# Input projections of an mLSTM / HGRN2 trunk: a weight tile's three passes one after the other instead of interleaved

**Trace summary.** How to read it: one execution, slowest core, us unless ns; L and a number is a source line. 1 busy time by engine, 2 the same in 40 slices (tenths; PEclk the granted TensorE clock), 3 DMA queues, 4 the chain that set the end, 5 groups by cost and what they waited for, 6 DMA issues and landing times.

```text
span 3362.1 us, 54467 instructions
## 1 busy us (share of the span) xinstructions
PE 3291.8 (98%) x22096; PEld 3214.9 (96%) x22096; DVE 1797.2 (53%) x2527; ACT 1158.1 (34%) x1306; POOL 78.6 (2%) x130
## 2 busy tenths in 40 slices
PE   7999999999999999999999999998999999999998
PEld 6999998999999999999999999988999999999998
DVE  6455454555534553455666666674555445544554
ACT  4233233333223322224444444443433223222233
POOL 2000000000000000000000000000000000000000
PEclk9999999999999999999999999998999999999999
DMA  5445444555555555555544444453555555555544
GB/s 135 140 114 165 126 129 139 138 150 150 150 150 150 149 150 150 146 142 144 145 127 126 126 126 126 126 139 89 150 150 150 150 150 150 149 150 148 149 132 116
DMA packets 856557, 470.10 MB, mean 140 GB/s; under 512 B 10424, under 2 KB 846144, under 8 KB 856480
## 3 DMA queue, kind: packets, MB, share of 16 engines
q1 hardware_dynamic: 846144, 433.22, 47.2%
q0 software_dynamic: 10144, 35.74, 3.4%
q10 hardware_dynamic: 192, 0.06, 0.0%
HBM read 447.46 MB, written 21.53 MB: 139 GB/s over the span
## 4 chain that ended last, share of the span: by engine, by line
PE 91%; DVE 3%; ACT 2%; DVEq 1%; DMA 1%; issue 1%; SPq 0%; ACTq 0%; POOL 0%; POOLq 0%
PE bank L319 28%; PE bank L321 27%; PE bank L320 27%; PE bank L1509 2%; DVE w_lo L309 2%; ACT w_hi L303 1%; PE bank L1390 1%; PE bank L1560 1%; PE bank L1404 1%; DVEq L1234 1%; PE bank L1548 0%; PE bank L1384 0%; DMA out_dram<-arena 0%; DVE arena L1236 0%; DVE arena L1179 0%
## 5 line engine op out<-in xcount | busy, mean ns | idle before, releaser
L319 PE MATMUL bank<-h_hi,w_hi 128*128 128x320 f32 x4608 | 1455.5, 316 | 13.5 <-DVE w_lo L309 12.3
L321 PE MATMUL bank<-h_hi,w_lo 128*128 128x320 f32 x4608 | 1428.5, 310 | 0.0
L320 PE MATMUL bank<-h_lo,w_hi 128*128 128x320 f32 x4608 | 1428.5, 310 | 0.0
L309 DVE TENSOR_TENSOR w_lo<-raw,w_hi 128x2048 fp32r<-128x2048 f32 (+1 forms) x416 | 935.6, 2249 | 494.8 <-ACT w_hi L303 494.8
L303 ACT ACTIVATE w_hi<-raw 128x2048 fp32r<-128x2048 f32 (+1 forms) x416 | 780.0, 1875 | 760.4 <-PE bank L321 756.7
L319 PEld LDWEIGHTS bank<-h_hi,w_hi 128*128 128x128 f32 x4608 | 870.1, 189 | 27.1 <-DVE w_lo L309 16.9
L320 PEld LDWEIGHTS bank<-h_lo,w_hi 128*128 128x128 f32 x4608 | 870.3, 189 | 0.2
L321 PEld LDWEIGHTS bank<-h_hi,w_lo 128*128 128x128 f32 x4608 | 869.4, 189 | 0.0
L319 PE MATMUL bank<-g_hi,w_hi 128*128 128x320 f32 x1920 | 599.8, 312 | 13.0 <-DVE w_lo L309 6.6
L320 PE MATMUL bank<-g_lo,w_hi 128*128 128x320 f32 x1920 | 596.0, 310 | 0.0
L321 PE MATMUL bank<-g_hi,w_lo 128*128 128x320 f32 x1920 | 596.0, 310 | 0.0
(11 more groups left out here) (280 smaller groups left out, 1780.5 us busy)
## 6 DMA issues: line engine op xcount, KB each, us to landing
raw<-in_ffn_w_up_dram SPq DMA_DIRECT2D x176, 1024.0 KB, 5.7
raw<-in_ffn_w_down_dram SPq DMA_DIRECT2D x64, 1024.0 KB, 6.0
raw<-in_hgrn_w_in_dram SPq DMA_DIRECT2D x64, 1024.0 KB, 6.5
raw<-in_mlstm_w_in_dram SPq DMA_DIRECT2D x48, 1024.0 KB, 5.9
raw<-in_ffn_w_down_dram SPq DMA_DIRECT2D x32, 768.0 KB, 5.1
raw<-in_mlstm_w_out_dram SPq DMA_DIRECT2D x16, 1024.0 KB, 6.1
raw<-in_hgrn_w_out_dram SPq DMA_DIRECT2D x16, 1024.0 KB, 6.1
raw<-in_state_mlstm_C_dram POOLq DMA_DIRECT2D x8, 1024.0 KB, 8.8
```

Source lines behind the costliest of these rows:

```text
L309: dve.tensor_tensor(w_lo[:, s % 2, 0:ph.k * P], raw[:, s % ph.ring, 0:ph.k * P], w_hi[:, s % 2, 0:ph.k * P].bitcast(F32), ALU.subtract).th ...
L319: pe.matmul(out, tile_hi, hi[:, k, :], start=(k == 0), stop=False)
L320: pe.matmul(out, tile_hi, lo[:, k, :], start=False, stop=False)
L321: last = pe.matmul(out, tile_lo, hi[:, k, :], start=False, stop=(k == ph.k - 1))
```

**Old kernel.**

- median of 3 runs: 3362.74 us (3362.27 to 3363.33)
- span of the profiled execution, first to last instruction: 3362.1 us
- PE busy: 3291.8 us, 98% of the span
- VectorE, ScalarE busy: 1797.2 us (53%), 1158.1 us (34%)
- TensorE clock granted, mean: 0.988 of full speed
- bytes moved: 470.10 MB, mean 140 GB/s

**Task.**

```
layer 0:  x += mlstm_mixer(rms_norm(x));  x += swiglu_ffn(rms_norm(x))
layer 1:  x += hgrn2_mixer(rms_norm(x));  x += swiglu_ffn(rms_norm(x))
mixer:    proj = h @ w_in        (2048 x 6160 for mLSTM, 2048 x 8192 for HGRN2)
          q, k, v, gates = split(proj);  recurrence over chunks;  out = (...) @ w_out
ffn:      out = (silu(h @ w_up[:, :5632]) * (h @ w_up[:, 5632:])) @ w_down
outputs:  y of prompt and samples, and the new states C, n, m (8 heads) and S (16 heads)
```

**Patch.** The 48 tiles of M_IN and 63 of the 64 tiles of H_IN go through a new function. It first waits for `evac_done` (two tiles back) and `hi_done`, runs all 16 high x high matmuls, then all 16 with the low part of the activations, then waits for `lo_done` and runs the 16 with `w_lo`. The hook `before_k`, by which `old_states` and `old_S` put their small matmuls between the products, is called in the second of the three passes. The first tile of H_IN keeps the old function. All other phases (output projections and FFN) are unchanged.

```diff
+        def products_by_part(pe, ph, it, s, hi, lo, before_k=None):
+
+
+            n = ph.base + it * ph.per + s
+            out = bank[s % ph.banks][:, 0:T]
+            need(pe, evac_done, n - 1)
+            pe.wait_ge(hi_done, n + 1)
+            for k in range(ph.k):
+                pe.matmul(out, w_hi[:, s % 2, k * P:(k + 1) * P], hi[:, k, :], start=(k == 0), stop=False)
+            for k in range(ph.k):
+                if before_k:
+                    before_k(k)
+                pe.matmul(out, w_hi[:, s % 2, k * P:(k + 1) * P], lo[:, k, :], start=False, stop=False)
+            pe.wait_ge(lo_done, n + 1)
+            for k in range(ph.k):
+                last = pe.matmul(out, w_lo[:, s % 2, k * P:(k + 1) * P], hi[:, k, :], start=False, stop=(k == ph.k - 1))
+            last.then_inc(gemm_done, 1)
...
-                    products(pe, M_IN, it, s, h_hi, h_lo, (lambda k: old_states(it, k)) if s == 5 else None)
+                    products_by_part(pe, M_IN, it, s, h_hi, h_lo, (lambda k: old_states(it, k)) if s == 5 else None)
...
-                    products(pe, H_IN, it, s, h_hi, h_lo, between)
+                    first = s == 0 and one_back is None
+                    (products if first else products_by_part)(pe, H_IN, it, s, h_hi, h_lo, between)
```

**Forecast.** The prediction took PE, busy in 98% of the span, as the bound. Span 3362.1 - 9.0 (waits) + 0 + 0 + 13.7 (clock) = 3366.8, plus 0.6 for the runs' median, gave 3367.5 us; range 3352.5 to 3378.

**Outcome.** Change in run time: +0.39%.

The changed kernel takes 3372.18 us (median of 5, 3371.35 to 3383.3); the kernel before took 3363.26 in runs beside it (5 runs, 3362.27 to 3363.62). The ratio is 1.0039, 95% interval 1.0025 to 1.0053: slower by 0.4%. The five times lie on two levels, three near 3371.5 and two near 3383. Of a second set of six (e8), one lies on the lower level and four at 3380 to 3383; the sixth took 7713.7 us at a mean granted clock of 1.00, which is unexplained and left out of the medians. The execution profiled is one of the upper level: 3383.3 us, span 3381.8, to be set against a span of 3362.1 before.

The account below looks back on a forecast made before the run.

Parts of the forecast that it names:

- The two mechanisms: Waits for `w_lo` in H_IN go, gaining 9.0 us; PE's clock falls in M_IN's tile 5, losing 13.7 us.
- no change: Outcome class of a time between 3356.0 and 3369.5 us, given 0.44; faster had 0.25, slower 0.31.
- The 14 waits of H_IN: PE's waits for `w_lo` before tile 1 of H_IN heads vanish: 14 x 0.64 = 9.0 us gained, range 7.6 to 10.1.
- The fit: At `h5` behind H_IN's tile 1, VectorE's factors would be ready 0.11 to 0.03 us before PE arrives, so no new wait.
- The start of M_IN: The single 0.7 us wait for `w_lo` there gains nothing, since PE then waits longer at L1364: 0 us.
- The new waits and the moved hook: Three waits instead of one in 111 tiles, and small matmuls moved to the second pass: each taken as 0 us.
- In the rest of M_IN PE never waits for `w_lo`: After the 0.7 us wait at M_IN's start, no further wait for `w_lo` was seen in that phase.
- The clock: Thin stretch in M_IN's tile 5 lowers PE's clock in 6.5 of 8 heads at 2.1 us each: 13.7 us lost, ends 0 and 25.
- Clock holds: Rival: only the H_IN waits go and M_IN's clock does not fall in tile 5: 3353.7 us, chance 0.26.
- H_IN falls too: Rival: the clock also falls in 15 H_IN heads at 1.2 us, 18 us more: 3385.5 us, chance 0.11.
- A new wait at `h5` and the fall: Rival: H_IN's gain turns into a wait at `h5` and the clock falls: 3376 us, chance 0.06.
- Nothing moves: Rival: the H_IN gain is lost and the clock holds: 3362.7 us, chance 0.07.

Follow-up runs that it names:

- e8: The changed kernel measured once more, with nothing altered: median 3382.42 us, ratio 1.0051 against the kernel before.
- e1: The changed kernel, but tile 5 of each M_IN head interleaved by the old function: 3351.65 us, ratio 0.9966 against the kernel before.
- e2: The changed kernel, but tile 5's small matmuls in M_IN stand ahead of every third of its 48 products, across the passes: 3351.37 us, ratio 0.9965.
- e4: The kernel before, with the new function for tile 1 of each H_IN head alone: 3355.85 us, ratio 0.9978.
- e3: The kernel before, interleaved with one wait, but tile 5's eight groups of small matmuls in M_IN ahead of eight successive products: 3386.17 us, ratio 1.0067.
- e6: The kernel before, with the new function for tile 5 of each M_IN head alone: 3387.81 us, ratio 1.0074.
- e5: The kernel before with the new function for H_IN's tile 1 alone, and M_IN's four 64-row matmuls moved from behind tile 1 into tile 2: 3380.01 us.
- e9: The changed kernel with one useless 320-column product behind each group of small matmuls in M_IN's tile 5: 3358.86 us, ratio 0.9989 against the kernel before.

**Why the prediction was right in mechanism and short in size.**

The forecast was 3367.5 us and 3372.18 was measured, inside the range of 3352.5 to 3378. The two mechanisms were the right ones. The likeliest single outcome, no change, was not what came: the loss term was sized too small, and "slower" had 0.31.

That the number came so near is partly luck. Six of the ten executions at hand lie at 3380 to 3383, above the range, and e8's median is 3382.42; the median of the first five fell on the lower level. The terms below are read from an execution of the upper level, and there the forecast is 16 us short.

**The 14 waits of H_IN.** Forecast -9.0, measured -8.3: from the first to the last head's mark H_IN took 620.1 us before and 611.8 after, and a head 0.58 less. The forecast took 0.64 for what PE lost in front of tile 1. Here is the same stretch in the changed kernel, and what follows tile 1:

```profile
1751.47 1.16 PE L1527 MATMUL bank<-arena 128*128 128x128 f32 x8
1752.38 0.83 PE L338 MATMUL bank<-h_hi,w_hi 128*128 128x320 f32 x4
...
1759.35 0.32 DVE L1174 TENSOR_TENSOR arena<-arena 128x160 f32<-128x160 f32 x1
...
1759.81 0.41 PE L1549 MATMUL bank<-ident,arena 128*128 128x128 f32 x2
```

The eight L1509 started at 1807.98 and tile 1 at 1809.78, 1.80 us apart; now it is 0.91. PE really lost 0.89 us. The record of the last small matmul runs 0.25 us past the point at which a successor can start, and that part of a wait does not count as idle in PE's list; the weight loads' list of the kernel before has 11.6 us, 0.83 each. Of the 0.89, 0.29 comes back at `h5`: from tile 1's start to L1549 it was 1816.92 - 1809.78 = 7.14 us and is now 7.43. VectorE's chain did not move, as forecast: it ends the factors 8.20 us behind the start of the eight small matmuls (1759.67 - 1751.47), where it was 8.19. But PE, 0.89 us earlier and not 0.64, would be there 0.15 us ahead of that end, and L1549 starts 0.14 behind it. This wait again hides under the record of the last product in PE's list; the weight loads' list has it, 5.1 us in 14 times. The fit that the prediction gave 0.03 to 0.11 us was thus not there, and the wait that went was 0.25 larger than read; the two errors nearly cancel.

**The start of M_IN** gained nothing in the profiled execution, as forecast. The wait at L1382 grew by 0.4, not 0.7, and the rest, with more, stands in front of L1368. PE runs at 0.50 for 13.7 us at the start instead of 10.2. The first head is 3.8 us later at its end (124.10 against 120.29): 3.1 for tile 5, 0.7 for this. The 0.7 is no more than executions differ here: the same mark stands at 119.32 in e1 and 121.06 in e2, with the same start as the changed kernel, and at 119.67 in e4, with the start of the kernel before. Whether the start gains or loses some tenths is not shown.

**The new waits and the moved hook** cost 0 by themselves. The group distance is 0.60 us as worked out; e1 and e2, which have most of the change in them, are faster than before by at least what the waits give.

**"In the rest of M_IN PE never waits for `w_lo`"** was the wrong sentence. The kernel before, timeline of PE and VectorE around the start of tile 3:

```profile
260.80 2.29 DVE L309 TENSOR_TENSOR w_lo<-raw,w_hi 128x2048 fp32r<-128x2048 f32 x1 [0.28 <-ACT w_hi L303]
...
262.71 0.31 PE L321 MATMUL bank<-h_hi,w_lo 128*128 128x320 f32 x1
...
263.15 0.41 PE L319 MATMUL bank<-h_hi,w_hi 128*128 128x320 f32 x1
263.40 0.31 PE L320 MATMUL bank<-h_lo,w_hi 128*128 128x320 f32 x1
```

The low part ends at 263.09, and tile 3 starts 0.44 us behind the last product of tile 2, not 0.147. These 0.29 us are not in PE's list of waits, since the record of 0.31 covers the wait's first part. The weight loads' list of the kernel before has them, from 110 to 540 us, in the two heads of seven without a fall:

```profile
PEld bank L319 <- DVE w_lo L309: 0.8, 2, 0.4
```

The first product behind such a wait takes 0.25 us (263.15 to 263.40) instead of 0.147, another 0.1. Together that is the 0.4 per head by which e1 and e2 are faster than e4. In heads with a fall behind tile 1 the slower PE came to tile 3 after the low part. That is why a fall cost 1.16 before (61.81 - 60.65) and costs 1.54 with the hidden wait gone. In the first head, which has no small matmuls behind tile 1, tile 3 does not wait. For M_IN without a fall that makes 7 x 0.4 = 2.8 us of gain that the forecast lacked.

**The clock** was the term that failed in size: +13.7 forecast. A fall came in eight of eight heads instead of 6.5, and lasted 6.83 us in each; it cost 3.1, the upper bound, where I took 2.1 as the middle: 8 x 3.1 = 24.8. So heads took 64.9 us, above the 62 to 64 forecast. That the slowed stretch keeps the clock down, as the prediction put it as a condition, fits all of them: the remaining groups went at 1.10 us each and the clock came back only near the end of the third pass. Heads of other runs fit it too: where no group was left at the fall (second head of e8, first of e3) it lasted 3.41 us; with one left, 3.41 in one head (the first of e6) and 6.83 in the other seven of e3. Besides, falls behind tile 1 came in seven of seven heads, at 1.54, instead of five at 1.16: 10.8 - 5.8 = 5.0 us more in a term that the prediction held constant. In the profiled execution M_IN's end mark moved from 540.9 to 568.6 us: 27.7 = 24.8 + 5.0 + 0.7 at the start - 2.8 (seven hidden waits of 0.4). With H_IN's -8.3 this is 19.4 of the 19.7 us between the spans.

For the measured median the same terms would do if the lower level is that without falls behind tile 1: 3363.3 - 8.3 + 24.8 - 5.8 - 2.8 + 0.7 = 3371.9. Then the 11.1 us by which the clock term was short are mostly cancelled by two terms that the forecast did not have, 5.8 and 2.8. That is not shown, as the end of this section says.

**The rivals.** *Clock holds* (3353.7) is refuted by eight falls, and was near as a forecast of what the waits alone give: e1 and e2 measure 3351.4 to 3351.7, 2 us less, with the hidden waits and fewer falls behind tile 1 in it. The rule named with it ("TensorE: Matmul & The Clock Gate" of the Trainium skill, "Why this matters for your kernels") ties such falls to idle gaps between bursts. As the only cause it disagrees with these traces: PE was busy in 6.83 of 6.83 us of a fall and in the stretch ahead of it. In e5 falls came behind idle gaps of 2.66 us as well. *H_IN falls too:* no fall from 1740 to 2240 us. *A new wait at `h5` and the fall:* the wait exists, with 0.29 us, and takes back a third of the 0.89 that went. *Nothing moves:* refuted.

**What stays open.** The changed kernel has two levels of time, near 3371 and 3383. Both profiles are of the upper one. Executions near 3371.4 had a mean clock of 0.983 to 0.984 and those near 3383 of 0.980. The distance of 11.6 us is about what seven falls behind tile 1 cost (10.8), so the lower level may be an execution without these; but seven falls in tile 5 of 3.41 us instead of 6.83 would save as much, by time and by mean clock, and e8 shows one such. No execution of the lower level was profiled, and this is argued, not shown. Nor is it settled why a fall behind tile 1 comes in all seven heads of one execution, in two of e1, in one of e2 and in none of e9. The runs show only that it reacts to changes elsewhere in the head.

The best version is the change with the hook spread as in e2, or with tile 5 interleaved as in e1: 3351.4 and 3351.7 us, 0.35% faster than before and 0.6% faster than the changed kernel.

**What to carry to other kernels.**

When the order of passes is changed, look first at what is hooked between the products: what was spread over 48 of them may stand in a row afterwards, and at the same work per engine the clock can go. Read a gain and a loss of the same change from separate phases, and try the parts alone; here a gain of 11 us and a loss of 25 were one edit. And judge a wait by the distance between the starts of its neighbours, not by PE's list of waits, which leaves out as much as the record of the last matmul covers; the list of the weight loads' waits comes nearer.

**What was not expected of the hardware.**

- PE lost the full clock (1.00 to 0.50, the level of 1.2 GHz) without a moment of idle time, in every one of eight heads, behind groups of four 8-column matmuls with one 320-column product between them; in the third head it had run these for 3.6 us (228.56 to 232.13). With two such products between the groups (e9) or three (e2), it kept it.
- Useless work made the kernel faster: with 9.4 us of it the median fell by 13.3 us, or by 23.6 against that of e8.
- How long the clock stayed down hung on what was left of the thin stretch: 6.83 us with one and a half to two groups of eight left at the fall (the changed kernel), 3.41 with none left (the second head of e8, the first of e3).
- At 0.50 a pass of 16 products with its weight loads took 4.17 us against 2.35 at 1.00.
- The record of a product (0.31 us) is longer than the distance to its successor (0.147), so in PE's list a wait of 0.29 us was missing and one of 0.89 stood as 0.64. The weight loads' list had them as 0.4 and 0.83.
- The same program ran at two levels, 11.6 us apart, on one chip.
